# A hybrid decoder step: lead-in, sample key products and final tail rearranged

**Trace summary.** How to read it: one execution, slowest core, us unless ns; L and a number is a source line. 1 busy time by engine, 2 the same in 40 slices (tenths; PEclk the granted TensorE clock), 3 DMA queues, 4 the chain that set the end, 5 groups by cost and what they waited for, 6 DMA issues and landing times. The chain is left out here.

```text
span 1555.5 us, 20164 instructions
## 1 busy us (share of the span) xinstructions
PE 1457.7 (94%) x8083; PEld 692.7 (45%) x8083; DVE 640.2 (41%) x1041; ACT 217.2 (14%) x395; POOL 0.3 (0%) x5
## 2 busy tenths in 40 slices
PE   6999999968879999999999999999999999999976
PEld 4777777655644433333333333333333333333333
DVE  5555566354356323333333333333333233233243
ACT  3101100131200111111111111111011011011022
POOL 0000000000000000000000000000000000000000
PEclk9999999999989999999999999999999999999988
DMA  5899999729999958999999999999999999999940
GB/s 193 341 371 373 381 376 378 296 96 388 419 414 411 396 198 351 409 429 428 429 428 428 429 429 428 429 429 428 429 428 429 429 429 428 429 429 428 429 202 31
DMA packets 49120, 584.10 MB, mean 376 GB/s; under 512 B 6124, under 2 KB 8656, under 8 KB 12208
## 3 DMA queue, kind: packets, MB, share of 16 engines
q1 hardware_dynamic: 46760, 573.93, 88.8%
q10 hardware_dynamic: 2312, 9.48, 1.5%
HBM read 569.71 MB, written 67.80 MB: 410 GB/s over the span
## 5 line engine op out<-in xcount | busy, mean ns | idle before, releaser
L1905 PE MATMUL eG<-ring,hBT 128*64 128x512 f32 x1008 | 262.6, 599 | 2.4 <-DMA ring<-w 2.4
L1905 PE MATMUL eL<-ring,hBT 128*64 128x512 f32 x1008 | 259.0, 592 | 0.0
L1947 PE MATMUL eY<-ring,hBT 128*64 128x512 f32 x1024 | 233.9, 598 | 22.0 <-ACT hBT L1987 22.0
L2056 DVE SCALAR_TENSOR_TENSOR h<-eS,rgg,h 128x512 f32<-128x512 f32 (+1 forms) x192 | 135.0, 743 | 208.9 <-PE eS L1931 205.1
L2029 DVE TENSOR_SCALAR xT<-eG 128x512 f32<-128x512 f32 x32 | 22.1, 692 | 301.8 <-PE eL L1905 301.8
L1905 PEld LDWEIGHTS eL<-ring,hBT 128*64 128x64 f32 x1008 | 72.4, 137 | 143.9 <-issue 143.9
L433 PE MATMUL psT<-whi,xhi 128*128 128x512 f32 x336 | 136.0, 405 | 0.0
L1947 PEld LDWEIGHTS eY<-ring,hBT 128*64 128x64 f32 x1024 | 67.9, 136 | 144.5 <-issue 114.9
L433 PE MATMUL psT<-wlo,xhi 128*128 128x512 f32 x336 | 131.7, 392 | 0.0
L433 PE MATMUL psT<-whi,xlo 128*128 128x512 f32 x336 | 130.8, 389 | 0.0
L1905 PEld LDWEIGHTS eG<-ring,hBT 128*64 128x64 f32 x1008 | 66.1, 136 | 129.8 <-issue 119.5
(11 more groups left out here) (424 smaller groups left out, 1267.5 us busy)
## 6 DMA issues: line engine op xcount, KB each, us to landing
ring<-w SPq DMA_DIRECT2D x190, 2048.0 KB, 19.0
wraw<-w_in SPq DMA_DIRECT2D x42, 1024.0 KB, 8.3
k_s<-cache_k SPq DMA_DIRECT2D x8, 2040.0 KB, 12.6
v_s<-cache_v SPq DMA_DIRECT2D x8, 2040.0 KB, 13.2
ring<-CT ACTq DMA_DIRECT2D x8, 1024.0 KB, 11.4
C_s<-ring SPq DMA_DIRECT2D x8, 1024.0 KB, 16.1
k_s<-cache_k SPq DMA_DIRECT2D x4, 2032.0 KB, 11.5
v_s<-cache_v SPq DMA_DIRECT2D x4, 2032.0 KB, 12.3
```

Source lines behind the costliest of these rows:

```text
L1905: last = pe.matmul(ps[64 * hh:64 * hh + 64, :], xgT[:, k % 4, (k // 4) * CAP:(k // 4 + 1) * CAP], src[:, c, col:col + 512], start=False, s ...
L1947: last = pe.matmul(pY[64 * hh:64 * hh + 64, :], acT[:, k % 4, (k // 4) * CAP:(k // 4 + 1) * CAP], ring[:, c, col:col + 512], start=False, ...
L2056: dve.scalar_tensor_tensor(out=x, in0=pSc[c][0:R, :], scalar=rgg[0:R, t:t + 1], in1=x, op0=ALU.mult, op1=ALU.add).then_inc(S["acc"], 1)
```

**Starting point.**

- median of 3 runs: 1562.01 us (1559.85 to 1562.86)
- profiled execution, its own time: 1557.24 us
- its span in the profile: 1555.5 us
- TensorE busy: 1457.7 us (94%)
- VectorE, ScalarE busy: 640.2 us (41%), 217.2 us (14%)
- moved by DMA: 584.10 MB, mean 376 GB/s

**Reference program.**

```python
z = rmsnorm(x, norm1) @ w_in                      # q, k, v, o, i, f | aq, ak, av | ga, gb
hA, C, n, m = mlstm_chunkwise(q, k, v, i, logsigmoid(f), C0, n0, m0)
kf = concat([cache_k, rope(ak)], 1)               # sample: 8 sequences, strided windows
s = einsum('bthe,btjhe->bthj', rope(aq), kf[:, idx]) * E ** -0.5
hB = combine_groups(softmax(s) @ vf[:, idx])
h = h + (sigmoid(ga) * (hA @ w_pa) + sigmoid(gb) * (hB @ w_pb)) @ w_o
h = h + moe(rmsnorm(h, norm2), w1, b1, w2, b2)    # top 4 of 32
h = h + (p @ w_ple) * sigmoid(rmsnorm(h, norm3) @ w_ple_gate)
y = rmsnorm(h, norm_f)
```

**Modification.** Lead-in: the gate product runs as four row groups of 32, whose parts are summed by a second small product; each token tile has its own transpose bank; the first tile has its own load semaphore; the first chunk's products come in the order hi·hi, lo·hi, hi·lo. Attention: all eight key tiles are loaded and multiplied inside the prompt attention through three buffers, and the sample softmax opens the next stage. Tail: it stands in the experts' block, its first transposes stand inside the last expert's additions, and prompt tile 0 goes first.

```diff
+    psN = (psG, psT1, psT0)
...
             for k in range(KT):
-                last = pe.matmul(psG[0:GC, 0, 0:TOK], wif[:, k, :], xT[:, k, :], start=(k == 0), stop=(k == KT - 1))
+                g = k % 4
+                last = pe.matmul(psG[32 * g:32 * g + 32, 0, 0:TOK], wif[:, k, :], xT[:, k, :],
+                                 start=(k < 4), stop=(k >= 4), skip_group_check=True)
             last.then_inc(s_gp, 1)
-            pe.wait_ge(s_xs, 4)
+            def first_products(a, b, first):
...
+            pe.wait_ge(s_w[0], 16)
+            for k in range(nk):
+                for g in range(4):
+                    pe.matmul(psT2[32 * g:32 * g + 32, 0:w // 4], xT[:, k, SEQ:TOK],
...
+            pe.wait_ge(s_xs, 3)
+            first_products(xhi, whi, True)
+            pe.wait_ge(s_rowa, 1)
+            for c in range(2):
+                last = pe.matmul(psG[32 * c:32 * c + MH, 1, 0:TOK], CAc("expert")[:, c * MH:(c + 1) * MH], gparts,
+                                 start=True, stop=True, skip_group_check=True)
+            last.then_inc(s_gp, 1)
+            pe.wait_ge(s_xs, 5)
+            first_products(xlo, whi, False)
+            pe.wait_ge(s_lo, 1)
+            first_products(xhi, wlo, False).then_inc(s_free, 1)
...
+            for b in range(NB):
+                if b == 2:
+                    sp.wait_ge(s_cb, 16)
+                if b >= 3:
+                    sp.wait_ge(s_used, b - 2)
+                sp.dma_start(KEYS[b % 3][:, :], KT_cache[b].rearrange("d h k -> d (h k)")).then_inc(s_kv[b % 3], 16)
+            for b in range(2):
+                sp.wait_ge(s_used, 7 + b)
+                sp.dma_start(KEYS[b][:, :], VK[b].rearrange("k t n -> k (t n)")).then_inc(s_kv[b], 16)
...
             for i in range(len(UNITS)):
+                if i + 2 < len(UNITS):
+                    scores(i + 2)
+                if i >= 1:
+                    key_part(i - 1, 1)
+                if i == 7:
+                    key_part(7, 1)
+                turned_weights(i)
+                if i >= 1:
+                    key_part(i - 1, 0)
+                    key_part(i - 1, 2)
+                if i == 7:
+                    key_part(7, 0)
+                    key_part(7, 2)
                 values(i)
...
+            value_tile(2)
+            value_tile(3)
+            state_tile(0)
+            value_tile(4)
+            value_tile(5)
+            state_tile(1)
...
-            scatter(E - 1, range(OUT))
+            scatter(E - 1, range(4))
+            if between:
+                between()
+            scatter(E - 1, (4, 5))
...
+        pe.wait_ge(s_wa, 96)
+        product(0, 0)
+        turn(pe, r, 2)
+        product(0, 1)
+        turn(pe, r, 1)
+        pe.wait_ge(s_x2e, 6 + 6 * r + 4)
+        for k in range(KT):
+            for g in range(4):
+                last = pe.matmul(fS[32 * g:32 * g + 32, 0:D // 4], uT[:, k, SEQ:TOK], wa_[k][:, g * 256:(g + 1) * 256],
...
+        product(1, 0)
+        product(1, 1)
```

More of the change, by code:

```diff
@@ L416, in _ @@
             for k in range(KT):
-                last = pe.matmul(psG[0:GC, 0, 0:TOK], wif[:, k, :], xT[:, k, :], start=(k == 0), stop=(k == KT - 1))
+                g = k % 4
+                last = pe.matmul(psG[32 * g:32 * g + 32, 0, 0:TOK], wif[:, k, :], xT[:, k, :],
+                                 start=(k < 4), stop=(k >= 4), skip_group_check=True)
             last.then_inc(s_gp, 1)
-            pe.wait_ge(s_xs, 4)
+            def first_products(a, b, first):
+                nk = CHUNKS[0][4]
+                wide = lambda x: x[:, 0, :].rearrange("p (k n) -> p k n", k=nk)
+                for t, ps in enumerate((psT0, psT1)):
+                    for c in range(MW // 512):
+                        for k in range(nk):
+                            last = pe.matmul(ps[:, c, :], a[:, k, t * P:(t + 1) * P], wide(b)[:, k, c * 512:(c + 1) * 512],
+                                             start=first and k == 0, stop=False)
+                return last
+            _, _, w, _, nk = CHUNKS[0]
+            pe.wait_ge(s_w[0], 16)
+            for k in range(nk):
+                for g in range(4):
+                    pe.matmul(psT2[32 * g:32 * g + 32, 0:w // 4], xT[:, k, SEQ:TOK],
+                              wraw[:, 0, :].rearrange("p (k n) -> p k n", k=nk)[:, k, g * w // 4:(g + 1) * w // 4],
+                              start=(k == 0), stop=False)
+            pe.wait_ge(s_xs, 3)
[9 more added lines that the diff above has]
+            first_products(xhi, wlo, False).then_inc(s_free, 1)
             for n, (i, z0, w, k0, nk) in enumerate(CHUNKS):
+                if n == 0:
+                    continue
                 pe.wait_ge(s_lo, n + 1)
@@ L500, in _, with normed @@
             link = Chain(dve)
-            for t in range(3):
+            def normed(t):
                 R = ROWS[t]
@@ L507, in _, with turned @@
                 dve.tensor_scalar(xn[0:R, t, :], h[0:R, t, :], rs[0:R, t:t + 1], None, ALU.mult).then_inc(s_xn, 1)
-            dve.wait_ge(s_small, 48)
-            for t in range(3):
+            def turned(t):
                 R = ROWS[t]
@@ L551, in _ @@
             AHEAD = NW - 1
-            for n in range(AHEAD):
+            for n in range(AHEAD + 1):
                 prepare(n)
-            dve.wait_ge(s_gp, 1)
-            for c in range(2):
-                dve.tensor_scalar(grow[:, c, :], psG[32 * c:32 * c + MH, 0, 0:TOK], bif[32 * c:32 * c + MH, :], None, ALU.add)
+            dve.wait_ge(s_gp, 2)
+            link.many(*[dve.tensor_scalar(grow[:, c, :], psG[32 * c:32 * c + MH, 1, 0:TOK], bif[32 * c:32 * c + MH, :], None, ALU.add)
+                        for c in range(2)])
             dve.wait_ge(s_c, 16)
@@ L588, in _ @@
             for n, (i, z0, w, k0, nk) in enumerate(CHUNKS):
-                if n + AHEAD < len(CHUNKS):
+                if n and n + AHEAD < len(CHUNKS):
                     prepare(n + AHEAD)
@@ L621, in layer @@
     kv0, kv1 = sb(kvs, "kv0", [P, AH * NKEY]), sb(kvs, "kv1", [P, AH * NKEY])
+    sqk = sb(kvs, "sqk", [P, 6, P])
+    qmask = sb(kvs, "qmask", [P, 3, NB, P])
+    psA = pb(kvs, "psA", [P, 2, 512])
     s_kv = [sem(kvs, f"s_kv{i}") for i in range(4)]
+    s_used = sem(kvs, "s_kv_used")
+    s_t, s_te, s_qm = (sem(kvs, n) for n in ("s_trans", "s_trans_out", "s_qmask"))
+    kv2 = sb(ap, "kv2", [P, AH * NKEY])
+    KEYS = (kv0, kv1, kv2)
     zat = za[:, :, :].rearrange("p t (c n) -> p c t n", c=3)
@@ L648, in _, with sample_turned, key_part @@
             sp.dma_start(cb[:, :], cb_in).then_inc(s_cb, 16)
-            for i, kv in enumerate((kv0, kv1)):
-                sp.dma_start(kv[:, :], KT_cache[i].rearrange("d h k -> d (h k)")).then_inc(s_kv[i], 16)
+            for b in range(NB):
[7 more added lines that the diff above has]
+                sp.dma_start(KEYS[b][:, :], VK[b].rearrange("k t n -> k (t n)")).then_inc(s_kv[b], 16)
         @block.tensor
         def _(pe):
+            def sample_turned(n):
+                for i in range(3):
+                    last = pe.transpose(psA[:, 1, i * P:(i + 1) * P], zaw[:, 3 * n + i, :], ident)
+                last.then_inc(s_t, 1)
+            def key_part(b, seg):
+                if seg == 1:
+                    pe.wait_ge(s_kv[b % 3], 16 * (b // 3 + 1))
+                bank, at, t0, nt, g = SEGS[seg]
+                pe.wait_ge(s_qm, 2 + g)
+                keys = KEYS[b % 3][:, :].rearrange("p (h k) -> p h k", h=AH)
+                for j in range(AH):
+                    last = pe.matmul(psA[32 * j:32 * j + 32, bank, at:at + nt * P], qmask[:, g, b, 32 * j:32 * j + 32],
+                                     keys[:, j, t0 * P:(t0 + nt) * P], start=(b == 0 and bank == 1), stop=(b == NB - 1),
+                                     skip_group_check=True)
+                if seg == 2:
+                    last.then_inc(s_used, 1)
+            sample_turned(0)
             for hd in range(12):
+                if hd == 2:
+                    pe.wait_ge(s_te, 1)
+                    sample_turned(1)
                 if hd >= 2:
@@ L867, in state_tile, with value_tile @@
                     j += heads
+            def value_tile(b):
+                if b >= 4:
+                    sp.wait_ge(s_used, NB + b - 3)
+                sp.dma_start(KV[b % 4], VK[b].rearrange("k t n -> k (t n)")).then_inc(s_kv[b % 4], 16)
             sp.wait_ge(s_stored, n_stored[0])
[L870 to L884, removed]
+            value_tile(2)
[4 more added lines that the diff above has]
+            state_tile(1)
+            sp.wait_ge(s_nm, 1)
+            state_tile(2)
+            sp.wait_ge(s_new, 1)
+            sp.wait_ge(s_rowd, 1)
+            sp.dma_start(nrow, n_rows).then_inc(s_ld, 16)
+            sp.dma_start(ntok, n_tok).then_inc(s_ld, 16)
+            value_tile(6)
+            value_tile(7)
             sp.wait_ge(s_mtse, MH)
@@ L971, in head_out @@
                 last.then_inc(s_num, 1)
[L973 to L981, removed]
```

(213 more changed lines are left out.)

307 lines of the change are left out of this document (108 added, 199 removed).

**Estimate beforehand.** The prediction took TensorE to bound the lead-in and the tail, and DMA the stretch behind the prompt attention. Savings of 6 + 15 + 7 = 28 us took 1562 to 1534 us, range 1519 to 1548.

**Outcome.** New time over old: 0.9905, so faster.

The changed kernel takes 1546.77 us (median of 4 runs, 1546.33 to 1546.98) against 1562.43 us (median of 4, 1559.85 to 1563.72): a ratio of 0.9905, 95% interval 0.9893 to 0.9916, or 15.7 us. The profiled execution of after took 1546.33 us with a span of 1544.5 us. The profiled execution of before was 5 us under its own median, so the two traces differ by 11.0 us of span only.

The account below looks back on a forecast made before the run.

Parts of the forecast that it names:

- sum of 6 + 15 + 7 us: Whole kernel: lead-in 6 us, attention 15 us net and tail 7 us faster, 28 us together.
- Lead-in, forecast 6 us: Lead-in, bound by TensorE: shorter gate product and earlier start save 6 us, as TensorE stays busy behind it.
- where 4 were forecast: Lead-in: four concurrent row groups need about a quarter of the gate product's 5.77 us, saving 4 us.
- where 2 were forecast: Lead-in: the earlier first tile and separate transpose banks give perhaps 2 us more.
- Attention, forecast 15 us faster: Prompt attention and the stretch behind it: loading and multiplying the late key tiles earlier saves 15 us net.
- The step that failed is the first one: Behind the prompt attention: DMA is the bound, at share 1.02 while TensorE works only 10.03 us of 15.
- the share had been read as 26 us: Behind the prompt attention: loading six late key tiles (11 MB at 430 GB/s) earlier removes up to 26 us.
- 5 us of lengthening of the prompt attention: Prompt attention: all key products cost about 14 us of TensorE, partly filling idle time, so it lengthens by 5 us.
- the heads' chain would bind before DMA: Behind the prompt attention: four mLSTM heads, a chain over three engines, then bind before DMA, leaving 15 us net.
- Tail, forecast 7 us: Tail, bound by TensorE: prompt tile 0 starts about 12 us earlier; sample product and two transposes leave 7 us saved.
- The way to a slower kernel: Heads take as long as before, their waits stretch prompt attention 17 us against 13 saved: 1566 us; slower 0.04.

**Why the time was right and a term of it wrong.**

**The main cause.** The kernel is faster by 15.7 us because of the tail and the lead-in; the move of the key steps costs time. With the tail's part alone the kernel took 1550.19 us against 1561.89 (11.7 us faster), with the lead-in's part alone 1555.77 us (6.1 us faster), and with the key steps moved alone 1565.25 us (3.4 us slower, interval 1.0017 to 1.0037). The forecast of 1534 us in a range of 1519 to 1548 held 1546.77 us near its upper end, but its sum of 6 + 15 + 7 us had one term of the wrong sign and one too small. That the time lies in the range is partly luck: the key steps missed their term by 18.4 us, and the 4.7 us that the tail gave beyond its own made up for some of it. Without these 4.7 us the time would be 1551.5 us, outside the range.

**Lead-in, forecast 6 us: right.** The gate product as four concurrent groups lasts 1.18 us instead of 5.77, which is 4.6 us less where 4 were forecast. It starts 3.6 us earlier where 2 were forecast: the first token tile no longer waits for the other loads (its first step on ScalarE starts at 4.49 us instead of 6.18), and the transposes no longer wait 1.54 us for a bank that they shared. The new product that sums the parts (0.66 us) and a wait for VectorE (0.68 us) take a little back. The second chunk starts 6.73 us earlier, the projection ends 6.76 us earlier, and 6.1 us of it reach the end of the kernel.

**Attention, forecast 15 us faster: wrong, it is 3.4 us slower.** The step that failed is the first one, that the stretch behind the prompt attention was bound by DMA because its share stood at 1.02 while TensorE worked 10.03 us of 15. A kernel like the one before, with 10.2 MB of key loads left out of that stretch, left DMA at a share of 0.09 in a 15 us window, and the whole kernel gained 2.2 us. The queue had work all the time, but little waited for it. TensorE's waits on DMA there were 5.0 us for a value tile, which is all that it lacked in that window of 15 us, and 4.5 us for the output weights. Without the key bytes they were still 3.7 and 4.3 us.

The Trainium skill (Perfetto Trace Analysis, section "Optimization Strategy") says to look for the gaps on the engine in question and for the semaphore that ends them. The trace agrees here: the list of waits showed 9.5 us of DMA, where the share had been read as 26 us.

The cost of the move was also sized too low: 5 us of lengthening of the prompt attention, where the trace has 12.4. The key products of a tile hold TensorE for 1.92 us, 15.4 us for the eight tiles, and the idle time that they could fill was 7.5 us, the fall of TensorE's waits for VectorE and ScalarE from 11.1 to 3.6 us. TensorE is then full (14.89 us of 15, before 9.25). It waits 3.20 us more for the last key tile, and the key products of two tiles fall into the last unit. With six tiles' products cut short in the changed kernel the loop over the eight units lost 4.6 us, but the wait for key tiles grew from 3.20 to 5.66 us and the kernel gained about 3 us. Both limits stand close together.

The next stage gives back only 5.2 us by the two traces, and about 9 us beside the traces of the kernels with the lead-in alone and the tail alone, although eight tiles' products and 9.5 us of DMA waits have left it. Part of the reason was shown: its opening now waits for a load of 128 bytes (m_rows) that the program issues behind two value tiles, 356.29 to 364.68 us. With this load issued before the key tiles TensorE's wait behind it disappears and the stage takes 89.9 us instead of 93.7 from its first product on; the kernel took 1544.22 us, about 2 us better, with overlapping intervals. The rest was not tested. What the traces show of it is a lower granted clock (0.83 as the mean of the six windows from 360 to 450 us, where the kernel before has 0.95 and the kernels with the lead-in alone and the tail alone 0.90 and 0.92), a wait of 3.00 us for the sample softmax that now opens the stage, and waits of the heads for VectorE, such as 2.44 us before the last head's scores. That the heads' chain would bind before DMA was forecast; that the key bytes did not bind before the change either was not seen.

The traces of before and after make the move 7.2 us dearer (145.6 us against 152.8 for both stages), and the kernel with only the key steps moved was 3.4 us slower. The trace of before is the odd one: it was 5 us under its median, and with the lead-in alone or the tail alone, which leave both stages as they were, the traces have 148.1 and 147.5 us. Against these the move costs 4.6 to 5.2 us. Traces are single executions, so the timed figure decides.

**Tail, forecast 7 us: right in mechanism, too small; it is 11.7 us.** The earlier start was sized well: from the last expert's first scatter product to the last sigmoid the traces have 46.6 us before and 39.0 after, 7.6 us less. What the forecast left out is the end chain, from that sigmoid to the end of the span: 11.7 us before and 7.9 after, 3.8 us less. The table of the square root is loaded while VectorE works, and the other two tiles are scaled while TensorE still multiplies.

**The way to a slower kernel** that the prediction named, heads as slow as before and a prompt attention stretched by TensorE, is much of what the attention part did. It was priced as 17 us of stretching against 13 saved elsewhere; it came as 12 to 14 us of stretching, of which the next stage gave back 5 to 9, against 17.8 us saved by the lead-in and the tail.

**What to carry to other kernels.**

A DMA share of 1.0 says that the queue has work, not that somebody waits for it: before moving bytes, add up the waits on DMA of every engine on the path (9.5 us of TensorE's here), and time the kernel with the bytes left out (2.2 us here). Look at all engines: TensorE's wait for the small load was listed under VectorE, which did the waiting on DMA. Before filling an engine's idle time with products from elsewhere, check whether that time is one long gap or many short ones in a chain (here nine waits of 11.1 us together, of which 7.5 were filled), and how far its buffers let the loads run ahead. When loads are moved forward in one queue, look for the small load that now stands behind them and put it first (about 2 us here).

**What was not expected of the hardware.**

A load of 128 bytes was issued at 356.29 us, and the engine that waited for it could start only at 364.68. Two tiles of 1,792 KB had been issued on the same queue from 353.45 on, and from 360 to 375 us the DMA engines moved 408 GB/s. The Trainium skill (DMA: Bandwidth & Descriptors, section "Queues, rings and completion order") says that each DMA engine takes the descriptors of one queue in order; the trace agrees, with 8.4 us for the small load behind the two tiles, and no such wait in the kernel before or when it was issued ahead of the key tiles.

After TensorE's wait of 3.00 us at the opening of the stage behind the prompt attention its granted clock was 0.50 from 362 us to 376, the lower of its two levels (1.2 of 2.4 GHz), with the wait of 4.38 us inside this time. In the kernel before it was 0.66 from 345 to 360 us, and 1.00 from 360 to 375. The value products of one tile took 3.22 us at 376.35 and 1.74 us when the clock had risen.
